# First key slice ahead of the own rows in three parts; half of the forget gates' chain, input-gate rows and root copies on GpSimd

### Which function is being tuned?

```python
xn = _rmsnorm(x, n1g)
z = xn @ w_in
bg, cg, xt, q, k, v, o, ig, fg = jnp.split(z, _SPLIT_IDX, axis=-1)
y_conv = _rmsnorm(bg * conv3(cg * xt), conv_g)
li = (ig + b_i).astype(f32)
lf = jax.nn.log_sigmoid((fg + b_f).astype(f32))
h, C1, n1, m1 = _mlstm_chunked(qh, kh, vh, li, lf, C0, n0, m0)
y_ml = jax.nn.sigmoid(o) * _rmsnorm(h, ml_g)
x = x + concat([y_conv, y_ml]) @ w_out
hn = _rmsnorm(x, n2g)
x = x + (jax.nn.silu(hn @ wg) * (hn @ wu)) @ wd
```

### What was edited?

- `STREAM` begins with the first key piece, followed by all four query pieces of the first step. The sample rows come in a transfer of their own (`xs`, 8 rows) ahead of everything, the first token quarter in one transfer instead of two halves, the own and halo rows behind them.
- TensorE: 5 warm-up products, 16 turns of the sample rows, token slices 0 and 1, one more warm-up product, then the first key step. Own rows are turned in three parts: behind token slice 2, behind `keys_of(1)`, and behind the four query pieces. `x8hl` is made by ScalarE and VectorE out of the turned sample rows. Their orders of splits follow.
- Forget gates: L1419 to L1429, `li5`, `rinv` and the root copy to `kv0` go from VectorE to GpSimd, which waits for `ratio_ok` and `ln_ok`; VectorE splits two pieces in a row instead.
- The four `gf` products stand in the last four `g` chunks instead of ahead of `down1`. Ahead of the last hidden chunk, ScalarE splits three more pieces and VectorE two more; VectorE splits two more ahead of the last `hc`.
- `FLIGHT` is 31, and the load of the last token quarter waits for the use of `xs`, whose buffer lies inside it.

The core of the diff:

```diff
-EARLY = 2
-STREAM = WITH_KEYS[:EARLY]
...
+STREAM = []
 for j in range(PIECES):
-    STREAM += [("k", j)] + WITH_KEYS[max(j * GROUP, EARLY):(j + 1) * GROUP]
+    STREAM += [("k", j)] + IN_STEP[j]
...
-FLIGHT = 33
+FLIGHT = 31
...
-            sp.dma_start(xo[0:T, :], x_own).then_inc(xo_in, 16)
-            sp.dma_start(xo[T:TH, :], x_slots[OWN0 - HALO:OWN0, :]).then_inc(halo_in, 16)
+            sp.dma_start(xs[:], x_sample).then_inc(xs_in, 16)
...
-                if n == 1:
-                    sp.dma_start(xr[:, 0, :, 0:XQ // 2], by_tile[:, :, 0:XQ // 2]).then_inc(x_in[0], 16)
...
                 if n == SLOT_OF["k", 0]:
+                    load_tokens(0)
                     load_values(0)
-                    sp.dma_start(xr[:, 0, :, XQ // 2:], by_tile[:, :, XQ // 2:XQ]).then_inc(x_rest, 16)
+                    sp.dma_start(xo[0:T, :], x_own).then_inc(xo_in, 16)
+                    sp.dma_start(xo[T:TH, :], x_slots[OWN0 - HALO:OWN0, :]).then_inc(halo_in, 16)
...
+            i_gate, f_gate = gates[:, :, 0:H], gates[:, :, H:2 * H]
+            tt, ts = pool.tensor_tensor, pool.tensor_scalar
+            pool.wait_ge(gates_ok, 2)
+            tt(li5[:, :, 0:H], i_gate[:, 0:ST], C["outside"].unsqueeze(2).to_broadcast([P, ST, H]), ALU.add)
+            pool.tensor_copy(li5[:, :, H:5], i_gate[:, 0:ST, 0:1])
+            pool.wait_ge(r_ok, 1)
+            pool.tensor_copy(kv0[:, :, 2 * P:2 * P + 1], rr[:, 0].unsqueeze(2))
+            link(ts(g_fmin[:], f_gate, 0.0, None, ALU.min))
+            pool.wait_ge(ratio_ok, 1)
+            pool.wait_ge(ln_ok, 1)
+            link(tt(g_z[:], g_z[:], g_ln[:], ALU.add))
+            link(tt(g_z[:], g_z[:], g_rec[:], ALU.mult))
+            link(tt(lf[:], g_fmin[:], g_z[:], ALU.subtract))
...
+            tt(lf5lo[:], lf5[:], lf5hi[:].bitcast(F32), ALU.subtract)
+            tt(lfa5lo[:], lfa5[:], lfa5hi[:].bitcast(F32), ALU.subtract).then_inc(lf_ok, 1)
+            pool.tensor_copy(rinv[:], rr[:, 0].unsqueeze(2).to_broadcast([P, ST, P])).then_inc(rinv_ok, 1)
...
+            warm(5)
             pe.wait_ge(ident_in, 16)
-            pe.wait_ge(xo_in, 16)
-            pe.wait_ge(halo_in, 16)
-            for b in range(3):
-                turn_own(b)
-            own("q", (0,))
+            pe.wait_ge(xs_in, 16)
+            for k in range(KT):
+                ins = pe.transpose(bank("xs")[:, k * TS:(k + 1) * TS], xs[:, k * P:(k + 1) * P], ident[0:TS, 0:TS])
+            ins.then_inc(use_ready, 1)
             turn_tokens(0)
-            own("q", (1,))
+            turn_tokens(1)
+            warm(1)
             open_use("V")
-            open_use("GK")
-            turn_tokens(1)
...
+                if j == 0:
+                    turn_own(1)
+                    turn_tokens(3)
+                pieces(0, 1)
...
+                if f >= FCH - CH:
+                    pe.wait_ge(gf_in, 16)
+                    open_wide("gf", f - (FCH - CH))
...
-            ahead(SLOT_OF["down0", 3])
+            ahead(SLOT_OF["down0", 6])
             hidden_high(FCH - 1)
+            ahead(SLOT_OF["down0", 12])
...
-            dve.tensor_copy(rinv[:], rr[:, 0].unsqueeze(2).to_broadcast([P, ST, P])).then_inc(rinv_ok, 1)
-            dve.tensor_copy(kv0[:, :, 2 * P:2 * P + 1], rr[:, 0].unsqueeze(2))
-            dve.wait_ge(const_in, 32)
-            tt(li5[:, :, 0:H], i_gate[:, 0:ST], C["outside"].unsqueeze(2).to_broadcast([P, ST, H]), ALU.add)
-            dve.tensor_copy(li5[:, :, H:5], i_gate[:, 0:ST, 0:1])
...
-            link(tt(g_rec[:], g_rec[:], g_e[:], ALU.mult))
+            tt(g_rec[:], g_rec[:], g_e[:], ALU.mult).then_inc(ratio_ok, 1)
             ahead(LAST["b0"] + 6)
-            dve.wait_ge(ln_ok, 1)
-            link(tt(g_z[:], g_z[:], g_ln[:], ALU.add))
-            link(tt(g_z[:], g_z[:], g_rec[:], ALU.mult))
-            link(stt(lf[:], f_gate, 0.0, g_z[:], ALU.min, ALU.subtract))
...
+            ahead(LAST["b0"] + 7)
             conv_out(0)
```

More of the change, by code:

```diff
@@ L652, in between_keys @@
                     ins.then_inc(use_ready, 1)
-                piece(2)
+                pieces(2, 3)
                 if j == 2:
@@ L666, in between_keys @@
                     ins.then_inc(use_ready, 1)
-                piece(3)
+                pieces(3, None)
+                if j == 0:
+                    turn_own(2)
             for j in range(PIECES):
@@ L882, in _ @@
                     hidden(f - 1)
+                if f >= FCH - CH:
+                    pe.wait_ge(gf_in, 16)
+                    open_wide("gf", f - (FCH - CH))
+                    pe.matmul(wide("gf", f - (FCH - CH))[0:T, :], ones[0:1, 0:T], gf[:, (f - (FCH - CH)) * N:(f - (FCH - CH) + 1) * N],
+                              start=True, stop=True).then_inc(wide_ready, 1)
                 open_use(f"u{f}")
@@ L892, in _ @@
             for n in range(CH):
-                if n == 1:
-                    pe.wait_ge(gf_in, 16)
-                    for i in range(CH):
-                        open_wide("gf", i)
-                        pe.matmul(wide("gf", i)[0:T, :], ones[0:1, 0:T], gf[:, i * N:(i + 1) * N], start=True,
-                                  stop=True).then_inc(wide_ready, 1)
                 open_use(f"down{n}")
@@ L929, in _, with own_high @@
             act.activation(spare[:, 0:1], spare[:, 2:3], ACT.Sqrt)
-            for b in range(3):
-                act.wait_ge(xof_ok, b + 1)
+            act.wait_ge(xof_ok, 1)
+            act.activation(x8hl[:, :, K8:K8 + TS], xsf, ACT.Copy).then_inc(x8_ok, 1)
+            def own_high(b):
+                act.wait_ge(xof_ok, b + 2)
                 k = slice(b * XB, min((b + 1) * XB, KT))
@@ L1003, in _ @@
                     values_high(2 * j + 2)
-                ahead(first + (6 if j else 2))
+                if j:
+                    ahead(first + 6)
                 turned_high(2 * j + 2)
-                ahead(first + (7 if j else 3))
+                if j == 0:
+                    own_high(0)
+                    ahead(first + 2)
+                    own_high(1)
+                else:
+                    ahead(first + 7)
                 turned_high(2 * j + 3)
-                ahead(first + (7 if j else 5))
                 if j == 0:
+                    ahead(first + 5)
                     square_own(0)
                     square_own(1)
+                    own_high(2)
+                ahead(following + 2)
                 if j == 1:
@@ L1242, in _, with own_float @@
             dve.memset(junk[:, 0:N], 0.0).then_inc(warm_ok, 1)
+            dve.memset(x8hl[:, :, 0:K8].bitcast(F32), 0.0)
             dve.wait_ge(vec_in, 16)
-            for b in range(3):
+            src, free = use("xs")
+            tt(xsf, src[:, 0:KT * TS].rearrange("p (k s) -> p k s", s=TS),
+               V["g1"].unsqueeze(2).to_broadcast([P, KT, TS]), ALU.mult).then_inc(xof_ok, 1)
+            dve.wait_ge(xof_ok, 1)
+            dve.sem_inc(free, 1)
+            dve.wait_ge(x8_ok, 1)
+            tt(x8hl[:, :, K8 + TS:], xsf, x8hl[:, :, K8:K8 + TS].bitcast(F32), ALU.subtract).then_inc(x8_ok, 1)
+            def own_float(b):
                 src, free = use(f"xo{b}")
@@ L1344, in _ @@
                     values_low(2 * j + 2)
-                ahead(first + (6 if j else 2))
+                if j:
+                    ahead(first + 6)
                 turned_low(2 * j + 2)
-                ahead(first + (7 if j else 3))
+                if j == 0:
+                    own_float(0)
+                    own_low(0)
+                    own_float(1)
+                    ahead(first + 2)
+                    own_low(1)
+                else:
+                    ahead(first + 7)
                 turned_low(2 * j + 3)
-                ahead(first + (7 if j else 5))
                 if j == 0:
+                    ahead(first + 5)
                     small_constants()
+                    own_float(2)
+                    own_low(2)
+                ahead(following + 2)
+                if j == 0:
                     dve.wait_ge(sqo_ok, 2)
@@ L1657, in _ @@
                     hidden_low(f - 1)
-                ahead(LAST[f"u{f}"] + (AHEAD if f < FCH - 1 else 0))
+                ahead(LAST[f"u{f}"] + (AHEAD if f < FCH - 1 else 2))
                 gate, gate_free = use(f"g{f}")
@@ L1668, in _ @@
                 dve.sem_inc(up_free, 1)
-            ahead(SLOT_OF["down0", 3])
+            ahead(SLOT_OF["down0", 5])
             hidden_low(FCH - 1)
```

86 lines of the change are left out of this document (46 added, 40 removed).

### What does the profiler show before the change?

One profiled execution on the slowest core, in us unless ns is written; L12 is line 12 of the kernel. 1 busy time (PEld: TensorE's weight loads), 2 busy tenths in 40 slices (PEclk: granted clock), 3 DMA queues, 4 the chain that ended last, 5 costly groups with the idle time before them and its releaser, 6 DMA issues.

```text
span 734.7 us, 11870 instructions; the slowest of 8 cores (731.2 to 734.7 us)
## 1 busy us (share of the span) xinstructions
PE 695.9 (95%) x3212; PEld 449.4 (61%) x3212; DVE 566.0 (77%) x672; ACT 480.2 (65%) x558; POOL 36.7 (5%) x81
## 2 busy tenths in 40 slices
PE   5899999989999999898999999999999869999995
PEld 2677767656688876555666666666555436566663
DVE  2585445687977677998999999998888759788884
ACT  2475543773555669576877777777666747577763
POOL 0007200000022300000000000000000000000000
PEclk7799999999999999999999999999999979999998
DMA  8979853486899899999999999999999999999992
GB/s 238 327 239 288 273 148 111 156 276 199 268 324 295 268 315 337 291 310 340 332 319 340 322 345 331 326 342 321 336 334 328 344 315 343 334 319 344 313 345 84
DMA packets 62945, 215.28 MB, mean 293 GB/s; under 512 B 6890, under 2 KB 10346, under 8 KB 62735
## 3 DMA queue, kind: packets, MB, share of 16 engines
q1 hardware_dynamic: 61626, 212.06, 88.6%
q10 hardware_dynamic: 1256, 2.47, 1.3%
HBM read 213.30 MB, written 1.20 MB: 292 GB/s over the span
## 4 chain that ended last, share of the span: by engine, by line
PE 72%; SPq 10%; DMA 6%; DVE 5%; issue 4%; ACT 1%; ACTq 0%; DVEq 0%
PE ps L498 17%; PE ps L500 17%; PE ps L499 17%; SPq L408 10%; DMA raw<-w_ffn 5%; PE ps L473 5%; DVE wlo L1219 3%; PE ps L564 3%; PE ps L565 3%; PE ps L566 3%; PE ps L549 1%; PE ps L781 1%; PE ps L779 1%; PE ps L780 1%; DMA consts_s<-consts 1%
## 5 line engine op out<-in xcount | busy, mean ns | idle before, releaser
L1219 DVE TENSOR_TENSOR wlo<-raw,whi 128x1024 fp32r<-128x1024 f32 x392 | 464.8, 1223 | 87.4 <-ACT whi L914 78.5
L914 ACT ACTIVATE whi<-raw 128x1024 fp32r<-128x1024 f32 x392 | 404.8, 1056 | 121.6 <-PE ps L500 57.7
L498 PE MATMUL ps<-whi,xn2hi 128*72 128x512 f32 x352 | 139.5, 396 | 6.9 <-DVE wlo L1219 6.4
L500 PE MATMUL ps<-wlo,xn2hi 128*72 128x512 f32 x352 | 138.5, 393 | 0.0
L499 PE MATMUL ps<-whi,xn2lo 128*72 128x512 f32 x352 | 138.3, 393 | 0.0
L498 PE MATMUL ps<-whi,hhi 128*72 128x512 f32 x176 | 71.8, 408 | 7.5 <-DVE wlo L1219 7.5
L498 PEld LDWEIGHTS ps<-whi,xn2hi 128*72 128x72 f32 x352 | 49.7, 141 | 44.8 <-issue 16.4
L499 PE MATMUL ps<-whi,hlo 128*72 128x512 f32 x176 | 71.5, 406 | 0.0
L500 PE MATMUL ps<-wlo,hhi 128*72 128x512 f32 x176 | 71.4, 405 | 0.0
L498 PE MATMUL ps<-whi,xohi 128*72 128x512 f32 (+1 forms) x144 | 59.1, 411 | 11.0 <-DVE wlo L1219 11.0
L500 PEld LDWEIGHTS ps<-wlo,xn2hi 128*72 128x72 f32 x352 | 49.8, 141 | 31.7
(11 more groups left out here) (326 smaller groups left out, 713.9 us busy)
## 6 DMA issues: line engine op xcount, KB each, us to landing
raw<-w_ffn SPq DMA_DIRECT2D x176, 512.0 KB, 18.4
raw<-w_down SPq DMA_DIRECT2D x88, 512.0 KB, 18.9
raw<-w_mix SPq DMA_DIRECT2D x48, 512.0 KB, 9.0
raw<-w_conv SPq DMA_DIRECT2D x48, 512.0 KB, 5.3
raw<-w_out SPq DMA_DIRECT2D x32, 512.0 KB, 11.7
xr<-x_slots SPq DMA_DIRECT2D x3, 1024.0 KB, 11.4
vraw<-w_kvg SPq DMA_DIRECT2D x4, 272.0 KB, 12.5
xr<-x_slots SPq DMA_DIRECT2D x2, 512.0 KB, 11.9
```

The source lines that it names most:

```text
L498: pe.matmul(out, hi(k), whi[:, kk, c], start=k == 0, stop=False)
L500: ins = pe.matmul(out, hi(k), wlo[:, kk, c], start=False, stop=k == last)
L914: act.activation(hi_of[piece][:], raws[at_of[piece]][:], ACT.Copy).then_inc(hi_ok, 1)
L1219: tt(los[j][:], raws[j][:], hi_of[piece][:].bitcast(F32), ALU.subtract).then_inc(lo_ok, 1)
```

### How fast was the old version?

| | |
|---|---|
| median of 3 runs | 736.18 us (735.44 to 736.24) |
| profiled execution | 736.2 us; span of its slowest core 734.7 us, of all cores 731.2 to 734.7 us |
| TensorE (PE) busy | 695.9 us (95%) |
| weight loads (PEld) | 449.4 us (61%) |
| VectorE (DVE) | 566.0 us (77%), of it the 392 low parts 464.8 us (1223 ns each) |
| ScalarE (ACT) | 480.2 us (65%), of it the 392 high parts 404.8 us (1056 ns each) |
| GpSimd (POOL) | 36.7 us (5%) |
| DMA | 215.28 MB, mean 293 GB/s |

### What happened to the run time?

Faster: a run takes 0.65% less time than it did.

The changed kernel takes 732.33 us as the median of 5 runs, the kernel before 736.24 us; the ratio is 0.9935 (95% interval 0.9917 to 0.9953), so 0.65% faster, about 4.8 us of 736. The forecast was 729.7 us in a range of 726.5 to 733.8.

The account below looks back on a forecast made before the run. It took TensorE to pace the stages up to 285 us, and early gains to pass through the full DMA stream to the end. -3.0 - 2.2 - 1.25 = -6.45 us against 736.2 us gave 729.7 us, range 726.5 to 733.8.

Parts of the forecast that it names:

- What bounds the kernel: Up to 285 us TensorE sets the pace; an early gain frees buffers sooner and starts the full stream sooner by as much.
- rival 4: Full weight stream: its bytes, not its start, set the end; only the end's slack is left, 734.95 us; chance 0.08.
- Part 1: Start: first key matmul at about 14.9 us, second key step at 34.7 instead of 37.76 us; -3.0 us.
- Rival 3: Start gives nothing: query pieces land as late as before, -0.5 instead of -3.0 us, 732.2 us; chance 0.12.
- Part 2: Forget gates: with the chain on GpSimd and two splits in a row, TensorE's waits for low parts go; -2.2 us.
- Rival 1: Forget gates: GpSimd's chain becomes the bound, 1.14 us per copy beside splits; +0.8 instead of -2.2, 732.8 us; chance 0.09.
- Rival 2: Forget gates: VectorE's splits block beside GpSimd, giving 2.5 us back to VectorE; gain 0, 731.9 us; chance 0.06.
- Part 3: End: TensorE's 1.34 us lag behind VectorE at the last piece, less 0.09 hand-over, is slack to win; -1.25 us.
- Rival 5: Start: the half clock spans the first key step's 62 matmuls, +6.0 us there, slower at 738.8 us; chance 0.07.

Follow-up runs that it names:

- the roots' copy: Changed kernel with GpSimd's copy of the roots ahead of the chain's last two instructions instead of behind them; mean span 732.49 us, +1.2 us.
- the end alone: Kernel before with only the moved gf products and earlier splits around the last hidden chunk; mean span 737.09 us, +0.4 us, ratio 0.9985.

### Why the prediction came out as it did

- **What bounds the kernel: right.** The lead of the early stages went through the stream unchanged (-5.53 us at `arow`, -5.45 at the last piece); rival 4 falls. `FLIGHT` 31 shows no cost: SP's waits from 300 to 460 us are still for TensorE's buffers (43 times, 53.4 us). No run changes it by itself.
- **Part 1, -3.0 us: the number came out by luck, as two errors cancelled.** The second key step was not at 34.7 but at 33.0 us (median), as in this run at most four key matmuls ran at the half clock and not 12: the product of zeros that I counted only as filling a gap keeps the clock up on most cores (the kernel without it). But I ended the sum there. The second step lost 1.6 us of it again, since VectorE does its constants, the third own part and six splits ahead of token slice 4; that wait (1.34 us) I had not looked for, and its removal gave 1.40 us. What was measured behind it is -2.94 us. Rival 3 falls: the second key step is 4.57 us earlier.
- **Part 2, -2.2 us: right in size and mechanism.** From the third key step to `arow` it is 2.3 us alone and 2.6 in the changed kernel, and 2.3 alone by spans. I put the chain's end 0.65 us ahead of the need; it was 0.56, of which 0.25 are the hand-over. Rival 1 falls, as `arow` doesn't wait; with one more slow instruction the wait would have begun, as the roots' copy shows.
- **Rival 2, blocked splits: falls for the chain, holds for the roots' copy.** VectorE's splits beside the chain start 1.14 to 1.17 us apart (1.14 before), while GpSimd's small instructions go from 0.2 to over 1.0 us. Beside the roots' copy one split lost 0.4 us (1.62 us long), about the 0.43 us that the prediction gave that copy, and not the 2.5 us of the rival. The Trainium skill, "SBUF — State Buffer", section "Who interferes with whom", lets whoever is first block the other. The trace agrees on both sides: the chain's instructions wait for splits (1.02 to 1.28 us), and a split waits for the copy (1.62 us).
- **Part 3, -1.25 us: the step that failed.** I read TensorE's lag behind VectorE's last split as a slack that its earlier work would take up. In the kernel before TensorE comes so late to the last 16 pieces that it finds them split (core 2 has no wait from 660 us on; of the others some wait once, 0.9 to 1.8 us). When it comes earlier, it meets VectorE's 2.4 us on the output of `down2` and waits 2.0 us; and behind the wait its first eight matmuls run at the lower clock on most cores, so that it needs 22.4 us for what took 20.8. So the earlier work was turned into a wait and a spell at the lower clock, and the lag did not shrink: at the median it is 1.9 us in the changed kernel (2.06 on core 2) and 1.2 with the end alone, 1.0 before. That the end would move without the spell, or if VectorE made that output behind the next splits, was not tried.
- **The time.** -6.45 us were forecast, and the ratio gives -4.8: the missing 1.25 us of part 3 is most of it; the rest is within the spread of the slowest core. By the time alone rivals 1 to 3 (731.9 to 732.8 us) are as near to what was measured as the forecast; it is the trace that tells them apart.
- **Rival 5 falls**: in this run the clock was up by the fifth key matmul at the latest, on four of six cores by the second.

### What carries over to other kernels?

Follow an edit to the step behind the one that it shortens: an engine that comes early there asks for a bank or a part sooner, and the queue that frees it may be full of work that could stand behind. Ahead of a stage paced by another engine's queue, moving an instruction within that queue helps little (the wait moves on by one piece); moving it off the engine helped here by its whole time (2.3 to 2.6 us for 2.5 us of work), as long as the other engine's end is priced for the company it keeps. Where the end follows a full stream, as here, work moved out of the last stage can buy waits and no time; look also at the clock behind such a wait.
